# Modulation products: in-place sums over chunks on VectorE and GpSimd, TensorE multiplying by ones

### Which function is being tuned?

```python
cs = jax.nn.silu(c)
for l in range(DEPTH):
    mod = (cs @ ada_w[l] + ada_b[l])[:, None, :]
    sh1, sc1, g1, sh2, sc2, g2 = jnp.split(mod, 6, axis=-1)
    h = rms_norm(x, norm1_g[l]) * (1.0 + sc1) + sh1
    y = mixer(h)                      # attention, projections in and out
    x = x + g1 * y
    h = rms_norm(x, norm2_g[l]) * (1.0 + sc2) + sh2
    x = x + g2 * hier_moe(h, ...)
```

### Which lines change?

In eight of the nine groups (all but group 0) a loaded modulation tile is first multiplied by the conditioning vector and summed over its eight chunks, in place in the ring; VectorE does 26 of these tiles, GpSimd six. TensorE then multiplies only the one remaining chunk by ones. The groups move: 1 and 2 into the first projection, 3 behind the first output projection, 4 and 5 into the second input projection, 6 behind the second output projection, 7 into the third block's input projections, 8 in front of the attention branch's output projection. The order of the loads follows. The branch merge reads the banks directly, by halves, and its transposes go token tile by token tile. Some marker memsets are dropped.

```diff
-MOD_TILE = [TILE["mod_a"], TILE["mod_b"], TILE["mod_b"] + 4, TILE["mod_h2"], TILE["mod_c"], TILE["mod_c"] + 4,
-            TILE["mod_h4"], TILE["mod_gated"], TILE["mod_merged"]]
+ORDER = [("mod_a", 4), ("evin", 1), ("mod", 1), ("evin", 1), ("mod", 1), ("evin", 1), ("mod", 2), ("evin", 1),
+         ("mod", 1), ("evin", 1), ("mod", 2), ("evin", 1), ("mod", 1), ("evout", 2), ("mod", 4), ("moe0", 24),
+         ("odin", 1), ("mod", 1), ("odin", 1), ("mod", 1), ("odin", 1), ("mod", 2), ("odin", 1), ("mod", 1),
+         ("odin", 1), ("mod", 3), ("cmp", 2), ("odout", 2), ("mod", 4), ("moe1", 24),
+         ("xbc", 2), ("mod", 1), ("xbc", 1), ("mod", 1), ("xbc", 1), ("mod", 1), ("z", 1), ("mod", 1), ("z", 1),
+         ("qkv", 3), ("ssdo", 2), ("gates", 4), ("mod", 4), ("atto", 1), ("wo", 2), ("moe2", 48)]
+POOL_SUMS = [(3, 0), (3, 1), (6, 0), (6, 1), (6, 2), (6, 3)]
+DVE_SUMS = [(_g, _a) for _g in range(1, 9) for _a in range(4) if (_g, _a) not in POOL_SUMS]
...
+        def mod_sum(G, a):                       # GpSimd
+            n = MOD_TILE[G][a]
+            pool.wait_ge(landed[n % NSLOT], LANDED[n])
+            w = ring[n % NSLOT][:].rearrange("p (c n) -> p c n", n=512)
+            c0 = C if G >= 6 else 0
+            for c in range(C):
+                ins = g.tensor_scalar(w[:, c, :], w[:, c, :], cact[:, c0 + c:c0 + c + 1], None, ALU.mult)
+            step(ins)
+            step(g.tensor_tensor(w[:, 0:4, :], w[:, 0:4, :], w[:, 4:8, :], ALU.add))
+            step(g.tensor_tensor(w[:, 0:2, :], w[:, 0:2, :], w[:, 2:4, :], ALU.add))
+            g.tensor_tensor(w[:, 0, :], w[:, 0, :], w[:, 1, :], ALU.add).then_inc(s["mod_sum_pool"], 1)
...
+        def mod_sum(G, a):                       # VectorE
...
+            acc = w[:, 0, :]
+            step(v.tensor_scalar(acc, acc, cact[:, c0:c0 + 1], None, ALU.mult))
+            for c in range(1, C):
+                ins = v.scalar_tensor_tensor(acc, w[:, c, :], cact[:, c0 + c:c0 + c + 1], acc, ALU.mult, ALU.add)
...
+        before = {0: [(1, 0)], 1: [(1, 1)], 2: [(1, 2), (1, 3)], 3: [(2, 0)], 4: [(2, 1), (2, 2)], 5: [(2, 3)]}
         for j in range(6):
+            for G, a in before[j]:
+                mod_sum(G, a)
             proj_out("evin", j, to_pb)
...
+                if name == "att2" and 1 <= t < 5:
+                    mod_sum(8, t - 1)
...
         def mod_tile(G, k):                      # TensorE
...
-            for c in chunks:
+            chunks = 1 if G else C
+            for c in range(chunks):
                 for q in range(4):
-                    ins = mm(B[MOD_RAW_BANK[G]][32 * q:32 * (q + 1), k * P:(k + 1) * P],
-                             cact[:, c0 + c:c0 + c + 1].broadcast_to([P, 32]), w[:, c, q * P:(q + 1) * P],
-                             start=c == 0, stop=c == C - 1)
+                    lhs = tri_one[:, P:P + 32] if G else cact[:, c:c + 1].broadcast_to([P, 32])
+                    ins = mm(B[MOD_RAW_BANK[G]][32 * q:32 * (q + 1), k * P:(k + 1) * P], lhs,
+                             w[:, c, q * P:(q + 1) * P], start=c == 0, stop=c == chunks - 1)
...
-        project("evin", 6, hT)
+        project("evin", 4, hT, {1: (1, 0), 2: (1, 1), 3: (1, 3)}, {2: (1, 2)})
+        mod_turn(1)
+        project("evin", 6, hT, {4: (2, 0), 5: (2, 2)}, {4: (2, 1), 5: (2, 3)}, 4)
...
         project("evout", 2, OT)
+        proj_evacuated(pe, PROJ["evout"])
+        mod_tiles(3)
...
-        mod_group(3)
-        mod_group(6)
-        mod_group(7)
...
         pe.wait_ge(s["branch_out"], 8)
+        mod_tiles(8)
+        mod_turn(8)
...
-        mod_group(8)
-        pe.wait_ge(s["merged_ready"], 1)
-        transposes("merged", from_tokens(pb, lambda c: D + P * c))
+        token_transposes("merged", pb, "merged_ready", 0, D)
...
-        v.tensor_tensor(mg, mg, pb[:, :, 2 * D:3 * D], ALU.mult)
-        step(v.tensor_tensor(satt, satt, pb[:, :, 0:D], ALU.mult))
-        v.tensor_tensor(mg, mg, satt, ALU.add).then_inc(s["merged_ready"], 1)
+        for tt in range(TT):
+            v.tensor_tensor(mg[:, tt], mg[:, tt], pb[:, tt, 2 * D:3 * D], ALU.mult)
+        for j in range(2):
+            half = slice(512 * j, 512 * (j + 1))
+            for tt in range(TT):
...
+                ins = v.tensor_tensor(satt[:, tt, half], satt[:, tt, half], bank[:], ALU.mult)
...
+                ins = v.tensor_tensor(mg[:, tt, half], mg[:, tt, half], satt[:, tt, half], ALU.add)
+                if j:
+                    ins.then_inc(s["merged_ready"], 1)
```

More of the change, by code:

```diff
@@ L41 @@
 GELU = ACT.Gelu_apprx_tanh
[L46 to L50, removed]
+ORDER = [("mod_a", 4), ("evin", 1), ("mod", 1), ("evin", 1), ("mod", 1), ("evin", 1), ("mod", 2), ("evin", 1),
[4 more added lines that the diff above has]
+         ("qkv", 3), ("ssdo", 2), ("gates", 4), ("mod", 4), ("atto", 1), ("wo", 2), ("moe2", 48)]
+TILES = {}
 _n = 0
-for _name, _k in PHASES:
-    TILE[_name] = _n
+for _name, _k in ORDER:
+    TILES.setdefault(_name, []).extend(range(_n, _n + _k))
     _n += _k
+TILE = {_name: _ns[0] for _name, _ns in TILES.items()}
 NTILES = _n
@@ L74 @@
     LANDED[_n] = _count[_n % NSLOT]
-MOD_TILE = [TILE["mod_a"], TILE["mod_b"], TILE["mod_b"] + 4, TILE["mod_h2"], TILE["mod_c"], TILE["mod_c"] + 4,
-            TILE["mod_h4"], TILE["mod_gated"], TILE["mod_merged"]]
-MOD_RAW_BANK = [2, 2, 2, 7, 2, 2, 7, 7, 7]
-MOD_TURN_BANK = [3, 3, 3, 6, 3, 3, 6, 6, 6]
+MOD_TILE = [TILES["mod_a"]] + [TILES["mod"][4 * _g:4 * _g + 4] for _g in range(8)]
+MOD_RAW_BANK = [2, 7, 7, 0, 7, 7, 0, 6, 2]
+MOD_TURN_BANK = [3, 6, 3, 1, 6, 6, 1, 7, 3]
+POOL_SUMS = [(3, 0), (3, 1), (6, 0), (6, 1), (6, 2), (6, 3)]
+DVE_SUMS = [(_g, _a) for _g in range(1, 9) for _a in range(4) if (_g, _a) not in POOL_SUMS]
 TRANS = {}
@@ L104 @@
                ("xbc", 4, 1, 1), ("z", 2, 1, 0), ("ssdo", 2, 1, 1),
-               ("atto", 2, 1, 1), ("wo", 2, 0, 1)]
+               ("atto", 2, 0, 1), ("wo", 2, 0, 1)]
 PROJ = {}
@@ L274, in mod_raw @@
     def mod_raw(G):
-        if MOD_RAW_BANK[G] == 7:
+        if G in (1, 4):
+            return tmp[:, 0, :]
+        if G in (3, 6, 7, 8):
             return Pm[:].rearrange("p a b -> p (a b)")[:, 0:512]
         return hT[:, 2 * (G % 2):2 * (G % 2) + 2, :].rearrange("p a t -> p (a t)")
[L280 to L306, removed]
     QKV_COL = (0, 512, 3072)
@@ L501, in kview, with columns @@
             return ring[slot][:].rearrange("p (c n) -> p c n", n=width)
-        def columns(w, n0, col0, tiles):
-            for j in range(tiles):
-                n = n0 + j
+        def columns(w, ns, col0):
+            for j, n in enumerate(ns):
                 load(n, n % NSLOT, kview(n % NSLOT),
@@ L584, in _, with modulations, projection @@
             sp.dma_start(stage[row:row + n, tile, 0:P], view).then_inc(s["rows_loaded"], 16)
-        columns(p["ada_w"][0], TILE["mod_a"], 0, 2)
-        sp.dma_start(x[:], p["x"].rearrange("b (a q) d -> q (b a) d", q=P)).then_inc(s["x_loaded"], 16)
[L587 to L590, removed]
+        def modulations(G, k0=0, k1=4):
+            w = (p["ada_w"][0], p["ada_w"][1], p["w_mod_2"][0])[G // 3]
+            columns(w, MOD_TILE[G][k0:k1], 2048 * (G % 3) + 512 * k0)
+        def projection(name, w, col0, j0, j1):
+            columns(w, TILES[name][j0:j1], col0 + 512 * j0)
+        modulations(0, 0, 2)
+        sp.dma_start(x[:], p["x"].rearrange("b (a q) d -> q (b a) d", q=P)).then_inc(s["x_loaded"], 16)
+        modulations(0, 2, 4)
+        evin, odin, win = p["ev_w_in"][0], p["od_w_in"][0], p["w_in_2"][0]
+        projection("evin", evin, 0, 0, 1)
+        modulations(1, 0, 1)
+        projection("evin", evin, 0, 1, 2)
+        modulations(1, 1, 2)
+        projection("evin", evin, 0, 2, 3)
+        modulations(1, 2, 4)
+        projection("evin", evin, 0, 3, 4)
+        modulations(2, 0, 1)
+        projection("evin", evin, 0, 4, 5)
+        modulations(2, 1, 3)
+        projection("evin", evin, 0, 5, 6)
+        modulations(2, 3, 4)
+        projection("evout", p["ev_w_out"][0], 0, 0, 2)
+        modulations(3)
         moe_small("moe0", p["moe_w_gate"][0], p["moe_w_up"][0], p["moe_w_down"][0])
         moe_rest("moe0", p["moe_w_gate"][0], p["moe_w_up"][0], p["moe_w_down"][0])
-        columns(p["ada_w"][1], TILE["mod_h2"], 0, 4)
-        columns(p["od_w_in"][0], TILE["odin"], 0, 5)
+        projection("odin", odin, 0, 0, 1)
+        modulations(4, 0, 1)
+        projection("odin", odin, 0, 1, 2)
+        modulations(4, 1, 2)
+        projection("odin", odin, 0, 2, 3)
+        modulations(4, 2, 4)
+        projection("odin", odin, 0, 3, 4)
+        modulations(5, 0, 1)
+        projection("odin", odin, 0, 4, 5)
+        modulations(5, 1, 4)
         for j in range(2):
@@ L597, in _ @@
             load(n, n % NSLOT, kview(n % NSLOT, 256), p["od_cmp_w1"][0, j].rearrange("(r p) f -> p r f", p=P))
-        columns(p["ada_w"][1], TILE["mod_c"], 2048, 8)
-        columns(p["od_w_out"][0], TILE["odout"], 0, 2)
```

(142 more changed lines are left out.)

77 lines of the change are left out of this document (46 added, 31 removed).

### What does the profiler show before the change?

One profiled execution on the slowest core, in us unless ns is written; L12 is line 12 of the kernel. 1 busy time (PEld: TensorE's weight loads), 2 busy tenths in 40 slices (PEclk: granted clock), 3 DMA queues, 4 the chain that ended last, 5 costly groups with the idle time before them and its releaser, 6 DMA issues.

```text
span 1570.3 us, 20744 instructions
## 1 busy us (share of the span) xinstructions
PE 1368.1 (87%) x8735; PEld 803.1 (51%) x8735; DVE 434.5 (28%) x1239; ACT 235.6 (15%) x589; POOL 80.8 (5%) x190
## 2 busy tenths in 40 slices
PE   3999889998997788989997998889988899856995
PEld 3446454444445555544436844554554456533674
DVE  1104452222103463432214073331135320001013
ACT  0004210010102353100112021102311111000000
POOL 1110000000110000000001000000000011101010
PEclk8999999999998699899997998999999799998998
DMA  8958728998743354369996432373357289999990
GB/s 325 356 145 292 229 104 284 353 349 318 258 155 130 110 195 158 121 208 370 333 359 230 156 127 92 107 273 130 107 183 246 74 260 342 348 336 295 333 290 28
DMA packets 264103, 357.54 MB, mean 228 GB/s; under 512 B 16086, under 2 KB 184463, under 8 KB 264011
## 3 DMA queue, kind: packets, MB, share of 16 engines
q1 hardware_dynamic: 234082, 335.72, 63.0%
q10 hardware_dynamic: 29929, 20.49, 4.5%
HBM read 355.14 MB, written 1.05 MB: 227 GB/s over the span
## 4 chain that ended last, share of the span: by engine, by line
PE 75%; DVE 10%; DMA 9%; issue 3%; ACT 2%; SPq 1%; POOL 0%; ACTq 0%; DVEq 0%; POOLq 0%
PE bank L1943 16%; PE bank L2105 7%; PE bank L2301 5%; DMA ring<-in_w_up 5%; PE bank L2131 4%; PE bank L2146 4%; PE bank L2546 4%; PE bank L2163 4%; PE bank L2033 4%; PE bank L1958 3%; PE bank L2366 3%; PE bank L2592 3%; PE bank L2271 2%; DMA ring<-in_w_down 2%; PE bank L2020 1%
## 5 line engine op out<-in xcount | busy, mean ns | idle before, releaser
L1943 PE MATMUL bank<-ring,hT 128*128 128x512 f32 x416 | 180.7, 596 | 3.2 <-ACT hT L810 3.0
L1943 PEld LDWEIGHTS bank<-ring,hT 128*128 128x128 f32 x416 | 79.4, 192 | 102.6 <-issue 99.1
L2105 PE MATMUL bank<-ring,A 128*64 128x512 f32 x512 | 113.4, 595 | 6.2 <-issue 3.2
L1943 PE MATMUL bank<-ring,OT 128*128 128x512 f32 x256 | 112.2, 599 | 3.0 <-ACT OT L1096 1.3
L2301 PE MATMUL bank<-ring,A 128*64 128x256 f32 x768 | 92.3, 395 | 19.8 <-DMA ring<-in_w_up 16.0
L1958 PE MATMUL bank<-ring,cact 128*32 128x128 f32 x2304 | 81.8, 296 | 25.0 <-DMA ring<-in_ada_w 16.7
L1958 PEld LDWEIGHTS bank<-ring,cact 128*32 128x32 f32 x2304 | 68.0, 119 | 36.9 <-issue 23.8
L2301 PEld LDWEIGHTS bank<-ring,A 128*64 128x64 f32 x768 | 55.9, 142 | 52.2 <-DMA ring<-in_w_up 18.7
L1943 PEld LDWEIGHTS bank<-ring,OT 128*128 128x128 f32 x256 | 48.9, 192 | 63.9 <-issue 60.2
L2105 PEld LDWEIGHTS bank<-ring,A 128*64 128x64 f32 x512 | 36.2, 137 | 72.0 <-issue 68.7
L2131 PE MATMUL bank<-pb 128*128 128x128 f32 (+1 forms) x512 | 64.4, 279 | 7.7 <-DVE A L1390 5.4
(11 more groups left out here) (403 smaller groups left out, 1646.3 us busy)
## 6 DMA issues: line engine op xcount, KB each, us to landing
ring<-in_ada_w SPq DMA_DIRECT2D x24, 2048.0 KB, 8.7
ring<-in_moe_w_gate SPq DMA_DIRECT2D x32, 1024.0 KB, 7.3
ring<-in_moe_w_up SPq DMA_DIRECT2D x32, 1024.0 KB, 10.0
ring<-in_moe_w_down SPq DMA_DIRECT2D x16, 2048.0 KB, 12.5
ring<-in_w_gate SPq DMA_DIRECT2D x16, 2048.0 KB, 18.0
ring<-in_w_up SPq DMA_DIRECT2D x16, 2048.0 KB, 17.0
ring<-in_w_in SPq DMA_DIRECT2D x13, 2048.0 KB, 12.3
ring<-in_w_mod SPq DMA_DIRECT2D x12, 2048.0 KB, 8.0
```

Source lines behind the costliest of these rows:

```text
L1943: ins = mm(B[2 * (m % 2) + tt][:], lhs[:, c, tt * P:(tt + 1) * P], w[:, c, :], start=c == 0, stop=c == C - 1)
L2105: ins = mm(B[4][n * b:n * (b + 1), :], h3[:, c, n * b:n * (b + 1)], wv[b][:, :, c, :], start=c == 0, stop=c == C - 1)
```

### What were the times without the change?

| what | value |
|---|---|
| median of 3 runs | 1579.91 us (1574.67 to 1580.56) |
| the profiled execution, its own time | 1572.02 us |
| its span | 1570.3 us |
| TensorE matmuls busy | 1368.1 us (87%) |
| VectorE busy | 434.5 us (28%) |
| ScalarE busy | 235.6 us (15%) |
| GpSimd busy | 80.8 us (5%) |
| moved by DMA | 357.54 MB, mean 228 GB/s, 356 GB/s in the slice from 39 to 79 us |
| chain that ended last | PE 75%, DVE 10%, DMA 9% |

### Faster or slower?

The edit cost 3.4% of the run time.

The changed kernel takes 1631.42 us (median of 10 runs, 1628.84 to 1635.02) against 1578.17 us before (median of 10), a ratio of 1.0337 with a 95% interval of 1.0315 to 1.036: 53 us slower, where 20 us faster was forecast. TensorE's matmuls are busy for 1345.7 us instead of 1368.1, VectorE for 613.8 instead of 434.5, GpSimd for 216.1 instead of 80.8, and the mean granted clock of TensorE, as a share of full speed in the profiles, falls from 0.941 to 0.905. In some executions the kernel before was in a slower state, and ratios are taken over the fast runs alone, so they are not exactly the quotients of the medians.

A forecast was written before the change was run, and what follows sets the result against it. TensorE was taken to bound the kernel where the change acts, but unevenly, its modulation products mostly filling idle time. Terms -8 -8 -5 -7 +6 +2 (the last for load stalls) gave -20 us: 1560 us, range 1543 to 1577.

The forecast's parts named there:

- the sums have tens of us before they are needed: GpSimd's modulation sums: much slack before their results are needed, so no cost in the forecast's sum.
- 6 for the 16 products in them and four more elsewhere: Input projections: 16 products of about 0.3 us inside the first two, four more in the third, cost 6 us.
- Without the products the attentions lose 16 us: First two attentions: modulation products mostly filled idle time; removing them takes 8 us off each.
- the clock for the second attention: Second attention: 8 us taken, not the full 18, since less work may lower the granted clock further.
- Five us won where groups 3, 6 and 7 had stood: Behind the first experts only the turn, 2 us, is won; groups 6 and 7 alike, 3 us together.
- Seven us won at the merge: Branch merge: of 13.7 us, 5 to 6 stay and 1 to 2 are added before; 7 us won.
- the way to the other side: Late loads or sums in projections, GpSimd slowing VectorE in attentions, 2 us in 15 places: 1590 us; slower had chance 0.08.

### Why was the prediction wrong?

**The main cause.** The change made the kernel 53 us slower, and the largest part, 24 us, is GpSimd's work on six modulation tiles in the background of the first two attentions: with those sums left out the kernel took 1607.1 us instead of 1631.4. The prediction's sum had put this at nothing, on the ground that the sums have tens of us before they are needed. GpSimd's multiplications are nearly harmless; with the 18 adds alone left out the two attentions won 25.8 of the 29.3 us that they won with no sums at all (the kernel took 1611.6 us, on another chip). While GpSimd adds one part of the ring to another (4.5, 2.4 and 1.5 us), a VectorE instruction with two operands in SBUF ends only when the add has ended, up to 0.6 us behind it: a pair of 1.03 us waited for two adds in turn and took 7.46 us. The size of GpSimd's instruction is not what matters, since an add of 128x512, the size of a multiplication, also made a VectorE instruction of 0.42 us last 1.75. These instructions sit in the softmax, which the attentions wait for. The Trainium skill, "SBUF — State Buffer", section "Who interferes with whom", says that a VectorE instruction with two SBUF inputs contends with a GpSimd instruction that reads SBUF, and calls the port pair that they share an exclusive lock. The adds agree with it (7.46 us beside them); the multiplications, which read SBUF too, agree little: beside them the pair took 1.03 us in most places, and no VectorE instruction took over 0.7 us more than usual, where one multiplication lasts 1.6.

**The second cause, 15 us.** The turn of modulation group 1 was put into the middle of the first projection, where TensorE can't go on without ScalarE's copy of the bank; ScalarE was issuing small loads for 12 us, which nobody had waited for before. With the copy ahead of the issues the kernel took 1616.5 us. The two input projections stayed at 88.6 and 94 to 96 us with all else repaired, against 82.5 and 89.0 before, so some 12 us, where the prediction had 6 for the 16 products in them and four more elsewhere. In the first, one product (0.36 us) with the restart of the projection behind it takes 0.55 us, and a turn with its wait for the copy 1.7 us, which the prediction's term left out.

**The third, 7 us.** VectorE's sums in the third attention stood in front of its copy of the last probabilities. Without these four sums that stage took 76.0 us instead of 83.2.

**Without the products the attentions lose 16 us, said the prediction.** This step failed by itself, apart from GpSimd. Even with no GpSimd sums they took 48.8 and 96.5 us, against 43.9 and 96.6 before. The products had filled waits for VectorE and ScalarE. Without them TensorE's granted clock fell from 0.99 to 0.71 in the first attention, so its own steps (scores, transposes, values), which are on the softmax's round trip, grew longer: a step's wide scores took 0.60 us before, and more than that in five of the eight steps without the products, up to 1.07. With filler made from constants put back, GpSimd's sums still left out, the clock was 0.98 and the first attention 43.8 us again. The prediction had named the clock for the second attention only, where 0.75 or 0.88 made no difference (96.5 and 96.0 us); in the first it is worth 4 to 5 us (47.9 or 48.8 us without filler). The Trainium skill, "TensorE: Matmul & The Clock Gate", section "What's actually happening", calls the throttled clock the default, released by activity; the first attention agrees, 0.98 with filler and 0.71 without.

**Five us won where groups 3, 6 and 7 had stood.** At most half of it came. Behind the experts there was next to nothing: from the first experts' start to the next projection 167.6 us before and 167.4 after, in the second block 173.2 and 172.9. The transposes there do start 1.5 us sooner behind the last addition (6.2 instead of 7.7 us), but TensorE, idle for 10 us now, makes them at a clock of 0.55 over that stretch instead of 0.98, in 1.94 us for eight instead of 1.04, and the next projection starts 6.2 us behind them instead of 5.0. Where group 7 had stood, the stretch from the z projection to the SSD branch's output projection went from 129.8 to 127.8 us, but the one behind it, up to the third attention's scores, from 30.9 to 32.8.

**Seven us won at the merge.** Right in kind and, at the merge itself, too small: the stretch from the attention branch's product to the next projection went from 27.5 to 17.5 us. But what was moved in front of it cost 9.6 us in the stage before, not 1 to 2: 7.2 of them the sums of the third cause, 2.4 the rest. Together almost nothing was won.

**GpSimd's sums have tens of us before they are needed, it said.** True and beside the point: they were in time. The prediction charged a sum to the engine that makes it; what it cost was another engine's waiting. This slip was named as part of the way to the other side, at 2 us in each of 15 places; the size was about right (25.8 us over 18 adds is 1.4 each), but slower had a chance of only 0.08, and the late copy was not seen at all.

**What stays open.** With GpSimd's sums, the late copy and the third attention's sums out, 0.6% remain (1.0026 to 1.0096). By the profiles, 15.8 us apart, the largest piece is the last experts' stage (8.5 us); the longer input projections (6 and 5 us), the first attention (4 us, its clock) and the third (2 us) follow, less the merge (10 us). No run isolated them. The last experts' stage took 330.5 us in the profile before and 333 to 348 us in the others with the same instructions; why wasn't tried. The stretch from the second output projection to the experts fell from 56.0 to 51.1 us, at a granted clock of 1.00 instead of 0.88, which was not forecast either. It does not stay so: 53.5 us with filler, and 54.4 us, at a clock of 0.92, without filler and without GpSimd's sums.

### What carries over to other kernels?

Before moving work to an "idle" engine, list what runs beside it and which of it reads two operands from SBUF: here 50 us of adds on GpSimd cost some 20 us of the whole. Place a sum, a turn or a copy so that the in-order queue of its engine holds nothing slow (DMA issues, another sum) in front of what TensorE waits for next. And matmuls that fill waits are free: taking them out wins nothing where another engine sets the pace, and may lower the clock (0.99 to 0.71 in the first attention, 4 to 5 us).

### What did the runs show of the hardware?

GpSimd's add of two SBUF operands (128x2048 float32, 4.5 us) held up VectorE instructions with two operands in SBUF, whatever their size (a 128x4 multiplication: 3.9 us instead of 0.17; a multiplication of 128x2 by a column: 3.1 instead of 0.23). It did not hold up those that read a bank (a copy of 128x384: 0.56 us), nor a reciprocal with a single SBUF operand (0.17 us, four times). GpSimd's multiplication by a scalar column (128x512, 1.6 us) held them up hardly at all, by less than 0.7 us. GpSimd was about three times slower than VectorE in that operation: 1.6 us against 0.5 us.

Issuing small loads kept ScalarE's queue for 12 us (two issues 7.2 us, one 4.3 us) while the large loads ran at 271 GB/s in that stretch. That it is the issue and not the data that holds the engine is shown by the copy behind it, which began at 113.25 us, before the last four of these loads had landed (114.5 to 115.9 us).

TensorE's clock rose with filler (from 0.63 to 0.87 in the first attention, from 0.73 to 0.80 in the second), but a fuller TensorE was not a faster kernel: 1639.7 us with filler alone against 1631.4. The stretches behind the two attentions were 1.3 and 2.4 us longer in that run. That filler did this is not shown, since they were as long in the run without filler and without GpSimd's sums (56.0 and 54.4 us, against 54.6 and 51.1 in the changed kernel).
